# Where the output projection's weights lie, when they are loaded, and beside which tile's attention each projection stands

## The diff under test

Four things are edited.

1. `w_out` gets the address of `w_in_hi`, and SP loads it in the first block, behind the stores of the first eight v tiles: block k once the last pass (tile 8, round 1) has used block k of the input weights. For that, pass 17 reports every block on `w_used` as pass 8 does, and ends with the same wait of PE for its own reports. The last v store and the store of the pooling state stand behind the eight loads on SP's queue. In the attention block `keep` and `beta` move up by the 32 KB that `w_out` leaves.
2. `jobs_in` now gives job t-1 to tile t, for every t from 1 to 8. Before, tile 1 had none and tile 5 had two.
3. The cast of the triangle moves from the head of DVE's attention program to job 8's piece 1, with its wait.
4. In the experts' block DVE makes the first `xeT_lo` ahead of the first two `w_lo` chunks instead of behind them.

```diff
+        p1 = ExitStack()
+        w_out = sb(p1, "w_out_sb", [P, KD, D])
+        p1.close()
         p1 = ExitStack()
         w_hi, w_lo = (sb(p1, f"w_in_{n}", [P, KD, 2 * AW], F32R) for n in ("hi", "lo"))
...
+                w_out_rows = A["w_out"].rearrange("(k p) n -> p k n", p=P)
+                for k in range(KD):
+                    sp.wait_ge(w_used, KD + k + 1)
+                    sp.dma_start(w_out[:, k, :], w_out_rows[:, k, :]).then_inc(s_wout, 16)
                 sp.wait_ge(v_ready, T_ALL)
                 sp.dma_start(O["v_all"][(T_ALL - 1) * P:T_ALL * P, :], v_sb[:, T_ALL - 1, :]).then_inc(s_v, 16)
...
-                        if i == T_ALL - 1:
+                        if T == T_ALL - 1:
                             ins.then_inc(w_used, 1)
                         elif k == KD - 1:
                             ins.then_inc(z_done, 1)
-                        if i == T_ALL - 1 and k == KD - 1:
-                            pe.wait_ge(w_used, KD)
+                        if T == T_ALL - 1 and k == KD - 1:
+                            pe.wait_ge(w_used, (rnd + 1) * KD)
                             pe.sem_inc(z_done, 1)
...
         p2 = ExitStack()
+        sb(p2, "w_out_place", [P, KD, D])
         keep = [sb(p2, f"keep{i}", [P, 2, SEQ + 1]) for i in range(2)]
         beta = [sb(p2, f"beta{i}", [P, 2, CHUNK]) for i in range(3)]
-        w_out = sb(p2, "w_out_sb", [P, KD, D])
...
-        jobs_in = {2: [0], 3: [1], 4: [2], 5: [3, 4], 6: [5], 7: [6], 8: [7]}
+        jobs_in = {t: [t - 1] for t in range(1, T_ALL)}
...
-                w_out_rows = A["w_out"].rearrange("(k p) n -> p k n", p=P)
-                for k in range(KD):
-                    sp.dma_start(w_out[:, k, :], w_out_rows[:, k, :]).then_inc(s_wout, 16)
                 sp.dma_start(g_ffn[:], A["g_ffn_bc"]).then_inc(s_c2, 16)
...
-                dve.wait_ge(s_c3, 32)
-                chain(dve.tensor_copy(tri[:], tri_f[:]))
                 for what, arg in dve_plan:
...
                             dve.tensor_tensor(out=pT_lo[:], in0=pT_raw[:], in1=pT_hi[:], op=ALU.subtract).then_inc(p_lo, 1)
+                            dve.wait_ge(s_c3, 32)
+                            chain(dve.tensor_copy(tri[:], tri_f[:]))
...
-                for j in range(2):
-                    split_lo(dve, j, 0, j, j)
                 copy_x(0, 0)
-                for j in range(2, 4):
+                for j in range(4):
                     split_lo(dve, j, 0, j, j)
                 copy_x(1, 1)
```

More of the change, by code:

```diff
@@ L204, in build @@
         s_v = sem("v_stored")
+        s_wout = sem("w_out_loaded")
         N_CONST = 6
@@ L688, in build @@
         p_w = pb(p2, "p_w")
-        s_wout = sem("w_out_loaded")
         GRP = 4
```

## The computation

```
z = rmsnorm(x) @ w_in                      # q | k | v | u, 512 columns each
attn = stick_breaking(q, k, v, bias)       # 8 heads of 64, strictly causal
pool = pool_mix(u, ...)                    # windows 2, 4, 8, 16, a map per group
h = h + concat(attn, pool) @ w_out         # the output projection
m = rmsnorm(h)
h = h + hier_moe(m)                        # top 1 of 4 groups, top 2 of 8 experts
h = h + sigmoid(rmsnorm(h) @ w_ple_gate) * (p @ w_ple_proj)
```

## The kernel as it stood

| what | us |
|---|---|
| median of 3 runs (lowest, highest) | 1396.86 (1396.52, 1398.14) |
| the profiled execution, its own time | 1391.26 |
| its span, first to last instruction | 1389.4 |
| PE busy in it | 1289.0 (93%) |
| DVE busy, ACT busy | 866.6 (62%), 779.6 (56%) |

### One profiled run, no edit

The page is one execution under the profiler, slowest core; times in us unless marked ns, Lnnn a source line. Parts: engine busy times, 40 slices in busy tenths (PEclk is TensorE's granted clock), DMA queues, the critical chain, the costliest instruction groups (busy, mean ns, idle before and its releaser), DMA issues. The chain is left out here.

```text
span 1389.4 us, 18490 instructions
## 1 busy us (share of the span) xinstructions
PE 1289.0 (93%) x6698; PEld 950.0 (68%) x6698; DVE 866.6 (62%) x787; ACT 779.6 (56%) x887; POOL 201.1 (14%) x207
## 2 busy tenths in 40 slices
PE   7999899959999999987999999999999999973998
PEld 3776566744655566645778787777777878852886
DVE  5435411105554576554788888888888888855554
ACT  5435311114543467534777777777877778744453
POOL 3000100000000000001122222222222222110000
PEclk9999999978999999999999999999999999996999
DMA  7766466350211111096699999999999999923552
GB/s 290 275 235 244 174 210 228 116 204 8 80 58 46 46 46 46 31 404 232 250 383 371 373 373 381 375 378 371 377 378 383 371 369 369 352 107 125 189 213 113
DMA packets 63866, 332.66 MB, mean 239 GB/s; under 512 B 12543, under 2 KB 12831, under 8 KB 49838
## 3 DMA queue, kind: packets, MB, share of 16 engines
q1 hardware_dynamic: 45374, 281.29, 51.9%
q0 software_dynamic: 18432, 50.56, 9.9%
HBM read 309.08 MB, written 39.74 MB: 251 GB/s over the span
## 5 line engine op out<-in xcount | busy, mean ns | idle before, releaser
L1331 DVE TENSOR_TENSOR w_lo<-w_gate,w_hi 128x2048 fp32r<-128x2048 f32 x64 | 146.5, 2292 | 46.6 <-ACT w_hi L1327 32.8
L1331 DVE TENSOR_TENSOR w_lo<-w_down,w_hi 128x2048 fp32r<-128x2048 f32 x64 | 146.4, 2287 | 12.3 <-ACT w_hi L1327 12.3
L1131 DVE TENSOR_TENSOR_SCAN keep<-keep 128x512 f32<-128x512 f32 (+3 forms) x96 | 88.5, 963 | 90.3 <-ACT beta L1056 90.0
L1331 DVE TENSOR_TENSOR w_lo<-w_up,w_hi 128x2048 fp32r<-128x2048 f32 x64 | 143.5, 2284 | 0.0
L398 PE MATMUL p_z<-w_in_hi,xT_hi 128*128 128x512 f32 (+1 forms) x288 | 119.1, 414 | 9.9 <-DVE w_in_lo L523 9.6
L1327 ACT ACTIVATE w_hi<-w_down 128x2048 fp32r<-128x2048 f32 x64 | 122.3, 1911 | 0.0
L1327 ACT ACTIVATE w_hi<-w_up 128x2048 fp32r<-128x2048 f32 x64 | 122.2, 1911 | 0.0
L1327 ACT ACTIVATE w_hi<-w_gate 128x2048 fp32r<-128x2048 f32 x62 | 118.5, 1912 | 0.0
L399 PE MATMUL p_z<-w_in_lo,xT_hi 128*128 128x512 f32 (+1 forms) x288 | 114.1, 396 | 0.0
L400 PE MATMUL p_z<-w_in_hi,xT_lo 128*128 128x512 f32 (+1 forms) x288 | 114.0, 396 | 0.0
L1342 PE MATMUL p_g<-w_hi,xeT_hi 128*128 128x512 f32 x256 | 104.1, 407 | 4.5 <-DVE xeT_lo L1550 4.5
(11 more groups left out here) (261 smaller groups left out, 2510.9 us busy)
## 6 DMA issues: line engine op xcount, KB each, us to landing
w_gate<-in_w_experts SPq DMA_DIRECT2D x32, 2048.0 KB, 13.0
w_up<-in_w_experts SPq DMA_DIRECT2D x32, 2048.0 KB, 16.1
w_down<-in_w_experts SPq DMA_DIRECT2D x32, 2048.0 KB, 8.3
v_sb<-in_cache_kT SPq DMA_DIRECT2D x64, 256.0 KB, 6.2
w_in_raw<-in_cache_v SPq DMA_DIRECT2D x64, 256.0 KB, 4.1
xT_raw<-in_xT_all POOLq DMA_DIRECT2D x16, 512.0 KB, 5.3
y_loaded<-expert_rows SPq DMA_DIRECT2D x8, 1024.0 KB, 6.8
x_res<-in_x_all POOLq DMA_DIRECT2D x9, 512.0 KB, 5.5
```

The costliest lines, as they stand in the source:

```text
L1131: ins = dve.tensor_tensor_scan(out=row, data0=row, data1=row, initial=first, op0=ALU.mult, op1=ALU.bypass)
L1331: dve.tensor_tensor(out=w_lo[slot][:], in0=chunk_of(c, par), in1=w_hi[slot][:], op=ALU.subtract).then_inc(lo_ready, 1)
```

## Expected

PE, busy 93% of the span, was taken to bound the kernel, with time only in its waits and low clock. 17.8 + 1.0 + 0 - 0.3 + 2.0 = 20.5 us off 1396.86 gave 1376.4 us, range 1371 to 1383.

## Timing with the edit

New time over old: 0.9846, so faster.

| what | us |
|---|---|
| changed kernel, median of 4 runs (lowest, highest) | 1373.37 (1371.81, 1377.20) |
| kernel before, beside it, median of 4 runs | 1397.50 (1396.52, 1398.52) |
| ratio, 95% interval | 0.9846 (0.9828 to 0.9864) |
| the profiled execution of the changed kernel, its own time; its span | 1377.2; 1375.4 |

The change makes the kernel 1.5% faster. The page after, for the earlier trace rows: PE has the same instructions (4 us more busy), and the ninth slice, which held 5 tenths before, holds 9.

What follows compares the result with a forecast made beforehand.

Steps and rivals of the forecast that it cites:

- the likeliest case: Whole kernel: all terms come as forecast, 1376.4 us, own range 1373.5 to 1379.5; chance 0.80.
- a larger gain by the clock: Whole kernel: the clock gives back more than forecast, time below 1373.5 us; chance 0.02.
- the 5.6 us that I carried over: Whole kernel: runs' median taken to stay 5.6 us above the profiled execution, as in the kernel before.
- the large term: Attention's head: PE's first turn no longer waits for the triangle's cast, 17.8 us gained.
- The triangle: Attention's head: DVE scans once the sigmoids are there, first turn at 298.3 instead of 316.1, 17.8 us gained.
- The jobs: Attention tiles 1 to 5: same work, one job per tile; the clock decides, +1.0 us gained (-2 to +3).
- the further fall that I priced at 1.6: Tile 1's last two units: narrow work could let the clock fall once more, 1.6 us lost.
- clock low through tile 1: Attention's tile 1: rival, low clock throughout loses 22 us instead of 3.3, ending at 1395; chance 0.02.
- `w_out` in the first block: End of the first block: loads keep pace, barrier not later, 0 us (from -5 to 0).
- The reports of pass 17: Before the barrier: PE waits for its own last matmul, -0.3 us, bounds 0 and -0.5.
- `xeT_lo` first: Experts' head: PE starts at 651.0 instead of 653.0, +2.0 us gained (from 0 to 2.1).
- if the clock's rise doesn't come earlier along with the start: Experts' head: condition under which up to 1 us of the 2.0 us gain is lost.

Runs made afterwards that it cites:

- e1: Kernel before with only the triangle's cast and its wait moved to job 8, `w_out` still loaded at the attention's head; median 1379.92 us, ratio 0.9875.
- e3: Changed kernel with the old table of jobs, none in tile 1 and two in tile 5; median 1377.21 us, ratio 0.9854 to before.
- e7: Changed kernel plus 14 extra 512-column matmuls keeping PE busy between pass 17 and the barrier; median 1370.12 us, ratio 0.9812 to before.
- e8: Changed kernel with the first `xeT_lo` put back behind two `w_lo` chunks; median 1377.40 us, ratio 0.9860 to before.
- e4: Kernel before with only the first `xeT_lo` moved ahead of the first two `w_lo` chunks; median 1393.81 us, ratio 0.9988.
- e9: e7 plus 6 extra matmuls behind the attention block's last product and 7 ahead of the first expert's products; median 1370.59 us, ratio 0.9804 to before.
- e10: e9 with 15 instead of 7 extra matmuls and the first `xeT_lo` again behind two `w_lo` chunks; median 1370.99 us, ratio 0.9805 to before.

## Review

### Why the prediction was right

Forecast 1376.4, measured 1373.37: within the range, and 0.1 below the likeliest case's own, so just inside "a larger gain by the clock", which had 0.02. By the trace the sum is nearly exact: 20.5 forecast, 20.37 from the first score on. The ratio says 21.5 us (19.0 to 24.0, by 1397.5 times one less the ratio), and 20.4 lies in that; the runs can't say whether there is more.

Two things in this agreement are luck. The profiled execution was forecast at 1370.8 and took 6.4 more, most of it in the first stretch; the 5.6 us that I carried over as the median's distance above it came out as 3.8 below it. Errors of +6.4 and -9.4 leave the 3.0 by which the median is below the forecast. And in the sum the jobs and `xeT_lo` brought 0.9 less each than forecast, which is made up by 0.3 more at the head and by 1.0 in stretches that no term covers. What the runs bear out is the large term and its mechanism.

*The triangle: 17.8, measured 18.14.* The scan starts 0.10 us after the sigmoids as forecast, the turn 1.44 after them (1.35 forecast), PE waits 0.27 (0.2). The 0.3 us more come from the sigmoids, which end 1.90 us after the first score instead of 2.31. e1 shows that nothing is late next, even with `w_out` in flight.

*The jobs: +1.0 (-2 to +3), measured +0.11*, from three parts. The rise in tile 1 comes 4.65 us after the first turn, where I had 6.5; before it was 9.3, so half the difference, 2.3, is won, not 1.4. The fall within 402 to 454 of before, at 438.0 and 3.4 us long, is gone: 1.7 won, which I hadn't counted. And the further fall that I priced at 1.6 came and lasted 6.8 us, 3.4 lost. That these add to +0.6 and the stretch gained 0.11 leaves 0.5 open. The further 0.28 from tile 6 to the last job's rows goes with the table too, as e3 shows. The rival "clock low through tile 1" was the right worry in the wrong kernel: it happens in e1 and e3, where tile 1 has no wide work, 20.5 and 17.0 us of it.

What I had not seen: with the wait gone and the table unchanged, tile 1 loses more by the clock than before. That is what e1 shows: low for 20.5 us of nearly unbroken work, where before the 30.8 us at the low level had 18.0 of waiting in them. The table has next to no value by its waits; what more it has it gets from the clock, by one trace of e3 2.5 us.

The Trainium skill, TensorE: Matmul & The Clock Gate, section "HAM oscillation — how this bites in real kernels", lays the slow restart to the gap of waiting. For the 18 us wait the traces don't agree: e1 and e3 don't have it and are low for 20.5 and 17.0 us. By its rule 4.65 us would have come back, 2.3 did. What took the fall at 302 away, in e7, is filling the short lulls ahead of it.

*`w_out` in the first block: 0, measured 0.* A block lands 4.8 us after its issue (median), not 1.27 as the bandwidth alone gave; so about three were outstanding instead of one or two. The barrier isn't later for it: pass 17 to first score is 20.71 for 20.62. SP waits 4.2 us for the pooling state instead of 1.3 and then 1.2 at the barrier instead of 4.2. So the pooling state's store does land later behind the blocks, by 2.9 us, the slack of 4.2 took it, and 1.2 are left of it. The Trainium skill, DMA: Bandwidth & Descriptors, section "Queues, rings and completion order", has the descriptors of one ring taken in order. The trace is in line with it: the state's store, issued at 294.72, is back at 299.3, 0.8 us behind the last block's landing (298.55); blocks and store merely sharing the bandwidth would look alike, so it shows no more than that.

*The reports of pass 17: -0.3, measured -0.09.* PE's wait stands there as forecast, 0.30 us ahead of line 362 at 293.45, and most of it is hidden.

*`xeT_lo` first: +2.0, measured 2.00 at the first product and 1.1 at expert 2.* No wait for `w_lo`, the experts keep their length. The 0.91 between is the loss that I named, "if the clock's rise doesn't come earlier along with the start": the rise comes 5.4 us after the first product instead of 3.5. The low stretch is 6.8 us long, as it was before (6.9), and the part of it that PE waits through is 2.0 shorter. I took the whole 2.0; it is 0.8 in e8, 1.6 in e4, and 1.70 with the clock held high (e9, e10).

The rest is 0.28 from tile 6 to the last job's rows, which is the table's, and 0.75 from there to the end of `w_ple_proj`'s product. No term of mine covers either. The 0.75 lies within what equal code shows there: 37.15 us in the changed kernel and 37.60 in e8, 36.91 in e9 and 38.29 in e10.

### What to carry to other kernels

A constant that is needed late and is waited for early costs what is queued ahead of it; look for such waits where an engine opens a block, and move the wait, not the transfer: it was 18 us at the head, of which the move alone (e1) kept 13.5 to the end of its trace. Behind a wait that goes look at the clock of the work that follows: 13 us of narrow matmuls didn't bring it back in e1 and e3, and with wide ones from 305.8 on it was back 3.1 us later. Or fill a short lull ahead with spare matmuls, and count what they cost (1.9 us) against the 2.2 to 5.3 us that came back in three traces. Compare traces between marks; a difference of two spans had 6 us in it from a stretch that the change doesn't touch.

### What the runs showed of the hardware

A busy PE doesn't always bring the clock back: at 97% busy the 1.2 GHz level stood for 17.0 us in e3 and 20.5 in e1, over 15 of them in matmuls of 128 and 256 columns. It ended 1.6 and 4.7 us behind the start of the first 512-column ones (320.0 and 313.6); in the changed kernel, where these start at 305.8, it ended 3.1 us behind them.

Nor do the wide ones alone bring it back. In the kernel before the rise comes at 325.4, 9.3 us after the first turn and in narrow work; PE's first wide matmul behind it is this:

```profile
327.45 1.08 PE L988 MATMUL p_w<-w_out_sb,attn_mixed_T_samples 128*128 128x512 f32 x2
```

In e3 (430.9 to 434.3) and e9 (408.9 to 412.3) low stretches of 3.4 us end without a 512-column matmul as well. So that the wide work of tile 1 brings on the early rise fits e1, e3 and the changed kernel, but isn't shown to be the rule.

The same content does not always fall: the end of tile 1 is alike in the changed kernel (a fall at 329.4 of 6.8 us) and in e7 and e9 (none), and e10, the same program as e9 up to there, falls at 326.1 for 6.8 us. What else decides it, the runs leave open.

Behind the experts all engines pass a block that is skipped. PE's wait over it is 24.5 us in the changed kernel and 21.7 in e7. In e7, e9 and e10, whose programs are some instructions longer, it takes 2.9 us less than in the other nine traces (21.6 to 21.7 for 24.5 to 25.0). No engine works there, and I found no cause. It is part of e7's and e9's gain over the changed kernel from first score to end in the traces (6.5 and 9.6 us). Of these 3.6 and 6.7 remain, and less the 1.9 that the matmuls cost ahead of the first score 1.7 and 4.8, in which the falls that come and go are still contained.
